# Splits at the borders of the feed-forward layers, later set-up, memory keys tile by tile, and a three-pass latent projection in MLA

### What does this kernel compute?

```python
# first stack, per layer
x = x + 0.5 * swiglu(rms_norm(x, ffn1_norm[l]), ...)
x = x + hybrid_mixer(rms_norm(x, mix_norm[l]), ...)
x = x + memory_cross_attention(rms_norm(x, cross_norm[l]), rms_norm(mem, mem_norm[l]), wq, wk, wv, wo)
x = x + 0.5 * swiglu(rms_norm(x, ffn2_norm[l]), ...)
# swiglu(h) = (silu(h @ w_gate) * (h @ w_up)) @ w_down
# MLA, its latent part
cq, ckv, k_rope = split(h @ w_in, (256, 128, 32))        # w_in is 1024 x 416
q = (rms_norm(cq, q_norm) @ w_uq); kv = (rms_norm(ckv, kv_norm) @ w_ukv); k_rope = rope(k_rope)
```

### What was edited?

Set-up: the memory's squares, exponential, logarithm, lower bounds and memory scaling move from ahead of the first feed-forward part into its blocks 2 to 8; the first gate split now stands ahead of the parts on ScalarE, the rest behind them. Borders: for f = 1, 3, 5 the last block no longer splits gate and up of the next part's block 1 between its own steps, nor the next part's down weights of block 0; they come after the block, around the norm, and after the next part's activation parts. TensorE's matmuls of block 1 wait for the high and the low part separately. Memory keys: the first key's matmuls wait for one memory tile each. MLA: `w_in` is loaded in block 2 of f = 6 rather than block 18 and split in four pieces in blocks 9, 11, 13 and 15; the latent projection becomes three fp32r passes; squares are taken from PSUM, norms and transposes go token tile by token tile, the rope key is turned and copied ahead of the latents, and the first two key/query products get banks of their own. Left out below are signals, unchanged helpers, VectorE's mirror of ScalarE's conditions, and moved bodies.

```diff
...
-                PE.wait_ge(*(gu_hi if b == 0 else gu_lo)[f, b, j])
+                PE.wait_ge(*(gu_hi if b < 2 else gu_lo)[f, b, j])
...
-                if b == 0:
+                if b < 2:
                     PE.wait_ge(*gu_lo[f, b, j])
...
+    IN_BLOCKS = (9, 11, 13, 15)
+    in_hi_t = arena_r[:, hT_parts_end + 4 * 512:hT_parts_end + 4 * 512 + KT * 416].rearrange("p (k n) -> p k n", k=KT)
...
+    def act_in_hi(ACT, c):
+        ACT.wait_ge(*loaded(("mla", "in")))
+        ACT.activation(in_hi_t[:, :, c * 104:(c + 1) * 104], in_columns(c, ring), ACTF.Copy).then_inc(*in_hi.tick(c))
+
+    def dve_in_lo(DVE, c):
+        DVE.wait_ge(*in_hi[c])
+        DVE.tensor_tensor(in_columns(c, ring_r), in_columns(c, ring), in_hi_t[:, :, c * 104:(c + 1) * 104].bitcast(F32),
...
-        act_parts(ACT, n, hT_hi)
-        if f == 0:
-            for b in range(2):
-                act_ffn_split(ACT, f, b)
+        if f > 0:
+            act_parts(ACT, n, hT_hi)
+        if f in (2, 4, 6):
+            act_dn_hi(ACT, f, 0)
...
-            if block_of(f, b + 1):
+            if follow:
+                act_gu_hi(ACT, *follow, 1)
+            if b < FB - 1:
                 if b > 0:
                     ACT.wait_ge(*dn_done[f, b - 1])
-                act_dn_hi(ACT, *block_of(f, b + 1))
+                act_dn_hi(ACT, f, b + 1)
+            if f == 6 and b in IN_BLOCKS:
+                act_in_hi(ACT, IN_BLOCKS.index(b))
+            if f == 0:
+                act_setup_later(ACT, b)
+        if block_of(f, FB):
+            for j in range(2):
+                act_gu_hi(ACT, f + 1, 1, j)
         for i in range(NT):
             act_squares(ACT, n + 1, i)
...
+        if block_of(f, FB):
+            dve_gu_lo(DVE, f + 1, 1, 0)
...
+        if block_of(f, FB) and f != 3:
+            dve_gu_lo(DVE, f + 1, 1, 1)
...
         w = (l, f"wk{n // 4}")
-        PE.wait_ge(*mem_T[l, KT - 1])
         PE.wait_ge(*loaded(w))
-        pe_project_T(PE, (l, "mk", n), weights(w, KT, 512), (n % 4) * P, P, memT, product_out[l, "mk", n])
+        pe_project_T(PE, (l, "mk", n), weights(w, KT, 512), (n % 4) * P, P, memT, product_out[l, "mk", n],
+                     ready=(lambda k: mem_T[l, k]) if n == 0 else None)
...
-        b = product_at["mla", "kq", s] = bank(PE, product_out["mla", "kq", s], LATER_BANK)
+        b = product_at["mla", "kq", s] = bank(PE, product_out["mla", "kq", s], s if s < 2 else LATER_BANK)
...
-        pe_turn(PE, n, lambda k: plain_done(n, k))
-        PE.wait_ge(*loaded(("mla", "in")))
-        for i in range(NT):
-            pe_project_N(PE, ("mla", "in", i), weights(("mla", "in"), KT, 416), 0, 416, i, hT, product_out["mla", "in", i], n)
+        pe_turn(PE, n, lambda k: h_lo[n, k])
+        PE.wait_ge(*in_lo[3])
+        w_lo = weights(("mla", "in"), KT, 416, ring_r)
+        for i in range(NT):
+            b = product_at["mla", "in", i] = bank(PE, product_out["mla", "in", i])
+            for k in range(KT):
+                PE.wait_ge(*h_lo[n, k])
+                for m, (h, w) in enumerate(((heads_hi, in_hi_t), (heads_lo, in_hi_t), (heads_hi, w_lo))):
+                    t = PE.matmul(psum[:, b, 0:416], h[:, k, i * P:(i + 1) * P], w[:, k, :], start=(k == 0 and m == 0),
+                                  stop=(k == KT - 1 and m == 2))
+            t.then_inc(*product.tick(("mla", "in", i)))
         banks = [bank(PE, latent_done(k)) for k in range(3)]
...
+        kr_bank = product_at["mla", "kr"] = bank(PE, rot_raw["mla", "kr"])
+        for i in range(NT):
+            PE.wait_ge(*kr_in[i])
+            t = PE.transpose(psum[:, kr_bank, i * P:(i + 1) * P], flat(kr_n[:, i, :, :]), ident[:, :])
+            if i == NT - 1:
+                t.then_inc(*mla_pe.tick("kr"))
+            PE.wait_ge(*latent_hat[i])
+            for k, b in enumerate(banks):
+                t = PE.transpose(psum[:, b, i * P:(i + 1) * P], ch_hat[:, i, k * P:(k + 1) * P], ident[:, :])
+                if i == NT - 1:
+                    misc_at["latent", k] = b
+                    t.then_inc(*mla_pe.tick(("latent", k)))
...
-        act_plain(ACT, n)
-        for i in range(NT):
+        act_parts(ACT, n, heads_hi)
+        for i in range(NT):
+            ACT.wait_ge(*product["mla", "in", i])
+            in_at = product_at["mla", "in", i]
+            ACT.activation(ch_hat[:, i, 0:256], psum[:, in_at, 0:256], ACTF.Square, accum_out=stat[:, 32 + 2 * i:33 + 2 * i])
+            ACT.activation(ch_hat[:, i, 256:384], psum[:, in_at, 256:384], ACTF.Square,
+                           accum_out=stat[:, 33 + 2 * i:34 + 2 * i]).then_inc(*latent_sq.tick(i))
             act_product(ACT, ("mla", "in", i), cn[:, i, :], P, 416)
...
+        act_rotate(ACT, ("mla", "kr"), P, mla_pe["kr"], ml_tmp[0])
         for k in (0, 2):
             ACT.wait_ge(*mla_pe["latent", k])
             ACT.activation(cT[:, k, :], psum[:, misc_at["latent", k], 0:S], ACTF.Copy, scale=small[:, 10 + k:11 + k]).then_inc(*latent_act.tick(k))
-        act_rotate(ACT, ("mla", "kr"), P, mla_pe["kr"], ml_tmp[0])
...
+        dve_parts(DVE, n, heads_hi, heads_lo)
+        for i in range(NT):
+            q, kv = (stat[:, 32 + 2 * i + j:33 + 2 * i + j] for j in range(2))
+            DVE.wait_ge(*latent_sq[i])
+            DVE.tensor_scalar(q, q, 1.0 / MLA_QR, EPS, ALU.mult, ALU.add)
+            DVE.tensor_scalar(kv, kv, 1.0 / MLA_KR, EPS, ALU.mult, ALU.add).then_inc(*latent_mean.tick(i))
+            DVE.wait_ge(*product_out["mla", "in", i])
+            DVE.tensor_copy(kr_n[:, i, :, :], cn[:, i, 384:416].unsqueeze(1).to_broadcast([P, 4, MLA_ROPE])).then_inc(*kr_in.tick(i))
+            DVE.wait_ge(*latent_rms[i])
+            DVE.tensor_scalar(ch_hat[:, i, 0:256], cn[:, i, 0:256], q, None, ALU.mult)
+            DVE.tensor_scalar(ch_hat[:, i, 256:384], cn[:, i, 256:384], kv, None, ALU.mult).then_inc(*latent_hat.tick(i))
         DVE.wait_ge(*mla_pe["latent", 1])
         DVE.tensor_scalar(cT[:, 1, :], psum[:, misc_at["latent", 1], 0:S], small[:, 11:12], None, ALU.mult).then_inc(*latent_dve.tick(1))
-        for i in range(NT):
...
-        ACT.wait_ge(*mem_in["mem"])
-        for i in range(NT):
-            t = ACT.activation(mem_hat[:, i, :], memraw[:, i, :], ACTF.Square, accum_out=stat[:, 16 + i:17 + i])
-        t.then_inc(*setup_act.tick("mem"))
         ACT.wait_ge(*setup_pe["gains"])
         ACT.activation(gains[:, :, :, :].rearrange("p n l k -> p (n l k)"), psum[:, misc_at["gains"], 0:P],
                        ACTF.Copy).then_inc(*setup_act.tick("gains"))
-        ACT.wait_ge(*setup_dve["less"])
-        ACT.activation(stat[:, 40:48], stat[:, 40:48], ACTF.Exp).then_inc(*setup_act.tick("exp"))
-        ACT.wait_ge(*setup_dve["lower"])
-        ACT.activation(lower[:, 3, :, :], lower[:, 3, :, :], ACTF.Ln).then_inc(*setup_act.tick("ln"))
+        ACT.wait_ge(*setup_act["gains"])
+        act_gu_hi(ACT, 0, 0, 0)
+        act_parts(ACT, 0, hT_hi)
+        act_gu_hi(ACT, 0, 0, 1)
+        act_dn_hi(ACT, 0, 0)
+        act_ffn_split(ACT, 0, 1)
+
...
+            ACT.wait_ge(*setup_dve["lower"])
+            ACT.activation(lower[:, 3, :, :], lower[:, 3, :, :], ACTF.Ln).then_inc(*setup_act.tick("ln"))
+        elif b == 6:
+            act_memory_squares(ACT)
+
...
+        DVE.wait_ge(*setup_act["gains"])
+        dve_parts(DVE, 0, hT_hi, hT_lo)
+        for b in range(2):
+            dve_ffn_split(DVE, 0, b)
+
+    def dve_setup_later(DVE, b):
+        if b == 3:
+            dve_lower_bounds(DVE)
+        elif b == 6:
+            DVE.wait_ge(*setup_act["ln"])
+        elif b == 8:
+            dve_memory(DVE)
...
-        sp_ffn(SP, 6, first_loads)
+        sp_ffn(SP, 6, first_loads, 2)
...
+        dve_gu_lo(DVE, 4, 1, 1)
         dve_ffn(DVE, 4)
...
```

More of the change, by code:

```diff
@@ L230, in program @@
     cq_hi, cq_lo = signal("cq_hi"), signal("cq_lo")
+    in_hi, in_lo = signal("in_hi"), signal("in_lo")
     ev_hi, ev_lo, qa_in = signal("ev_hi"), signal("ev_lo"), signal("qa_in", 16)
@@ L387, in block_of, with sp_ffn @@
         return (f + 1, b - FB) if f in (1, 3, 5) else None
-    def sp_ffn(SP, f, before_end=None):
+    def sp_ffn(SP, f, loads=None, at=FB - 4):
         for b in range(FB):
-            if b == FB - 4 and before_end:
-                before_end()
+            if b == at and loads:
+                loads()
             if block_of(f, b + 4):
@@ L475, in pe_down, with in_columns @@
             t.then_inc(*dn_done.tick((f, b)))
+    IN_BLOCKS = (9, 11, 13, 15)
+    in_hi_t = arena_r[:, hT_parts_end + 4 * 512:hT_parts_end + 4 * 512 + KT * 416].rearrange("p (k n) -> p k n", k=KT)
+    def in_columns(c, of):
+        return weights(("mla", "in"), KT, 416, of)[:, :, c * 104:(c + 1) * 104]
+    def act_in_hi(ACT, c):
[4 more added lines that the diff above has]
+        DVE.tensor_tensor(in_columns(c, ring_r), in_columns(c, ring), in_hi_t[:, :, c * 104:(c + 1) * 104].bitcast(F32),
+                          ALU.subtract).then_inc(*in_lo.tick(c))
     def act_ffn(ACT, f):
```

(125 more changed lines are left out.)

### What does the profiler show before the change?

One profiled execution on the slowest core, in us unless ns is written; L12 is line 12 of the kernel. 1 busy time (PEld: TensorE's weight loads), 2 busy tenths in 40 slices (PEclk: granted clock), 3 DMA queues, 4 the chain that ended last, 5 costly groups with the idle time before them and its releaser, 6 DMA issues.

```text
span 2456.3 us, 30891 instructions
## 1 busy us (share of the span) xinstructions
PE 2337.4 (95%) x12426; PEld 1910.1 (78%) x12426; DVE 1411.5 (57%) x2117; ACT 1181.4 (48%) x1944; POOL 33.7 (1%) x50
## 2 busy tenths in 40 slices
PE   7999999999999999999999899999999999989998
PEld 6888576788878885767788788786788788757886
DVE  5653874466566547654565655565656566435665
ACT  5543544455455434544554545434555455445553
POOL 0001000000000010000000000000000000000000
PEclk9999999999999999999999999999999999999999
DMA  7662432266656633323566566532466566414663
GB/s 220 193 207 98 167 103 104 104 190 187 190 167 184 193 133 137 104 103 138 159 192 184 150 194 197 167 103 99 125 203 183 154 201 185 166 35 129 202 184 111
DMA packets 446117, 383.59 MB, mean 156 GB/s; under 512 B 12557, under 2 KB 376090, under 8 KB 445850
## 3 DMA queue, kind: packets, MB, share of 16 engines
q1 hardware_dynamic: 445706, 380.58, 50.0%
q10 hardware_dynamic: 272, 1.05, 0.1%
HBM read 380.54 MB, written 1.05 MB: 155 GB/s over the span
## 4 chain that ended last, share of the span: by engine, by line
PE 89%; DVE 6%; ACT 3%; issue 1%; POOL 1%; DMA 0%; ACTq 0%
PE psum L446 27%; PE psum L469 19%; PE psum L451 14%; PE psum L718 7%; PE psum L710 7%; PE psum L572 3%; PE psum L1289 2%; PE psum L1525 2%; PE psum L679 1%; PE psum L632 1%; DVE arena_r L408 1%; PE psum L701 1%; DVE hat L283 1%; PE psum L299 1%; PE psum L892 1%
## 5 line engine op out<-in xcount | busy, mean ns | idle before, releaser
L446 PE MATMUL psum<-arena_r 128*128 128x512 f32 x2816 | 710.1, 394 | 4.5 <-ACT arena_r L403 4.5
L446 PEld LDWEIGHTS psum<-arena_r 128*128 128x128 f32 x2816 | 521.1, 190 | 108.7 <-DVE arena_r L314 8.5
L469 PE MATMUL psum<-arena_r 128*128 128x512 f32 x2112 | 513.1, 392 | 6.5 <-DVE arena_r L518 6.5
L469 PEld LDWEIGHTS psum<-arena_r 128*128 128x128 f32 x2112 | 385.2, 188 | 82.5 <-issue 9.7
L408 DVE TENSOR_TENSOR arena_r<-gu_w,arena_r 128x1024 fp32r<-128x1024 f32 x352 | 429.3, 1222 | 7.6 <-ACT arena_r L403 7.6
L486 ACT ACTIVATE arena<-psum 128x512 f32<-128x512 f32 x176 | 105.2, 597 | 626.6 <-PE psum L451 626.6
L451 PEld LDWEIGHTS psum<-arena_r 128*128 128x128 f32 x2816 | 385.2, 191 | 27.5
L511 DVE TENSOR_TENSOR arena<-psum,arena 128x512 f32<-128x512 f32 x176 | 121.7, 691 | 493.6 <-ACT arena L486 493.3
L451 PE MATMUL psum<-arena_r 128*128 128x256 f32 x2816 | 393.4, 283 | 0.0
L403 ACT ACTIVATE arena_r<-gu_w 128x1024 fp32r<-128x1024 f32 x352 | 368.7, 1051 | 0.0
L419 DVE TENSOR_TENSOR arena_r<-dn_w,arena_r 128x1024 fp32r<-128x1024 f32 x176 | 214.5, 1219 | 3.5 <-ACT arena_r L414 3.5
(11 more groups left out here) (290 smaller groups left out, 2201.1 us busy)
## 6 DMA issues: line engine op xcount, KB each, us to landing
gu_w<-in_ffn_w_gate SPq DMA_DIRECT2D x176, 512.0 KB, 4.0
gu_w<-in_ffn_w_up SPq DMA_DIRECT2D x176, 512.0 KB, 5.4
dn_w<-in_ffn_w_down SPq DMA_DIRECT2D x176, 512.0 KB, 5.9
ring<-in_w_in SPq DMA_DIRECT2D x14, 2048.0 KB, 8.5
ring<-in_cross_wk SPq DMA_DIRECT2D x4, 2048.0 KB, 9.7
ring<-in_cross_wv SPq DMA_DIRECT2D x4, 2048.0 KB, 8.0
ring<-in_w_out SPq DMA_DIRECT2D x4, 2048.0 KB, 8.9
ring<-in_cross_wq SPq DMA_DIRECT2D x4, 2048.0 KB, 7.7
```

Of the source, the lines that this page charges most:

```text
L446: PE.matmul(psum[:, g, :], gu_hi_t[:, s, j, k * P:(k + 1) * P], flat(hT_parts[:, k, :, :]), start=(k == 0), stop=False, skip_group_check=True)
L469: t = PE.matmul(psum[:, ACC[2 * i + half], :], l[:, s, i * P:(i + 1) * P], r[:, s, half * 512:(half + 1) * 512], start=(b == 0 and p == 0) ...
```

### What were the times without the change?

| | before |
|---|---|
| median of 3 runs | 2458.39 us (2457.13 to 2459.66) |
| profiled execution, time / span | 2457.57 us / 2456.3 us |
| mean granted clock of TensorE | 0.984 of full speed |
| busy share of the span: PE, VectorE, ScalarE, GpSimd | 95%, 57%, 48%, 1% |
| chain that ended last: PE, VectorE, ScalarE | 89%, 6%, 3% |
| mean rate of HBM reads and writes | 155 GB/s |

### Did it help?

Run time went down by 0.85%.

The changed kernel takes 2435.96 us (median; 2434.94 to 2439.82) against 2459.02 us before (2457.13 to 2459.88): 23.1 us less, a ratio of 0.9915 with a 95% interval of 0.9903 to 0.9926. The profiled execution has a span of 2433.6 us against 2456.3, at a mean granted clock of 0.988 of full speed against 0.984.

What follows compares the result with a forecast made beforehand. TensorE was taken to bound the feed-forward parts, with gains where it waits: set-up 5.3, memory keys 4.8, borders 2.1 and MLA 7.5 sum to 19.7 us, so 2458.4 becomes 2438.7 us, range 2433 to 2446.

Steps and rivals of the forecast that it cites:

- the gain lies where TensorE waits: Whole kernel: no TensorE work added in the feed-forward parts, so gains lie at set-up, borders, memory keys and MLA's latent part.
- set-up: Before the first feed-forward part: memory and lower-bound work moved away, so TensorE's first block starts 5.3 us earlier than 21.72 us.
- memory keys, two layers: First key's matmuls run along with the tile copies instead of waiting for all eight (2.92 us): 2.4 us per layer, 4.8 in all.
- three borders: Ends of feed-forward parts: residual additions end 0.9 us earlier, less 0.2 for a split: 0.7 each, 2.1 us in all.
- MLA's latent part: Projection and stages up to key/query: 2.8 us from fp32r passes, 4.7 from tile-wise norms, transposes, copies and rope key; 7.5 us.
- a quarter of half: Memory keys: the first key's matmuls, given as that share of 14.08 us (3.5 us), run along with the tile copies.
- The strongest way to be slower: Set-up work, projection split and early load overrun three blocks, 8.3 us each: 25 us lost against 19.7, giving 2464 us; slower 0.02.

### Why was the prediction right?

The kernel was forecast at 2438.7 us (2433 to 2446), 19.7 us faster, and took 2435.96, 23.1 us faster. The claim that the gain lies where TensorE waits held, but no term of the sum came out at its size. Set-up was put too high and the other three too low, so that part of the total's closeness is luck:

| part | forecast, us | lead won there between the two traces, us | returned when put back alone (medians), us |
|---|---|---|---|
| set-up | 5.3 | 2.1 | 4.0 |
| memory keys, two layers | 4.8 | 7.9 | 6.5 |
| three borders | 2.1 | 3.4 | 3.4 |
| MLA's latent part | 7.5 | 10.2 | 9.8 |
| sum | 19.7 | 23.6 | 23.7 |

The lead is how much earlier the same matmuls of the changed kernel start; 0.9 us of the 23.6 is lost again in other stages, and 22.7 is left at the end. Executions of one kernel differ by several microseconds, so that the medians add up to nearly the whole gain is no proof that the parts share nothing; for the set-up, where the trace with the old set-up says 1.7 us and the median 4.0, its worth stays open between these.

**The main cause is MLA's latent part.** With it alone put back the kernel takes 2445.72 us: 9.8 of the 23.1 us return. The prediction gave it 7.5: 2.8 for three fp32r passes in place of a plain float32 projection, and 4.7 for norms, transposes and copies that go token tile by token tile. The traces show 12.48 to 9.55 us for the projection (2.9, less 0.8 lost in the transposes ahead of it, which took 2.73 us instead of 1.93) and 8.75 to 3.73 us from its end to the key/query stage (5.0). With the plain projection put into the new order the first returned and the second stayed at 3.73 us, so of these two stretches the larger gain is order, not arithmetic. The rest was not in the sum: by the second key/query product the lead has grown by another 2.2 us, and by 0.8 us more up to f = 7. Of the 2.2, 0.95 us appears between the first two key/query products, which got banks of their own, and 0.6 us in the rope products (1.72 to 1.10 us), where the granted clock rose. How much of this the three passes bring by keeping the clock up was not settled: with the plain projection in the new order four executions took 2434.49 to 2443.02 us, and in the slowest 3.9 us were lost behind the projection, at a lower clock.

**Memory keys: mechanism right, size too small.** The wait for one tile instead of eight was put at 2.4 us in each of two layers, 4.8 in all (the words "a quarter of half" were a slip: the 3.5 us, one key of four, are a quarter of the 14.08 us). The first key starts after one copy of 0.37 us instead of eight of 2.92, about 2.5 us per layer as forecast. Left out was TensorE's clock, which can fall during the keys; with all eight tiles awaited again the kernel took 2442.49 us, 6.5 us more. Between turning the memory tiles and the first key TensorE stood still for 3.24 us before the change and 0.78 us after it. The matmuls of the first four keys took 16.98 us in the second layer before, at 0.50 of full clock for the first 5.9 us and at full clock then, and 16.86 and 15.77 us when the wait was put back; one by one, 14.05 us in both layers of each trace. The Trainium skill, in "TensorE: Matmul & The Clock Gate", section "HAM oscillation", says that waits between groups of matmuls can take the clock back to half rate. These traces agree as to the cause; that it struck one layer of one execution and both of another is theirs alone.

**Set-up: the step that failed.** "I put the first block 5.3 us earlier." The first matmul did start 5.4 us earlier (21.72 to 16.32), and near 14 us for the first weights was right (14.14), though what lands then are the up weights: the split of a block's gate weights waits for both, and the gate weights were there at 12.4 us. Left out was that the weights of block 2 are only asked for once block 0's splits have emptied their buffer: they were issued at 21.22 us, only 2.8 us earlier than before (24.04), and landed at 27.3 (the gate weights alone at 25.6; no run lets the split go by these). ScalarE, which executes in order, stood in front of their split with block 0's gate behind it, and TensorE waited 2.46 us; the down matmuls then took 4.35 us instead of 2.75, at a granted clock of 0.51 from 32.16 to 35.10 us. The first part ended 2.1 us earlier, not 5.3. When ScalarE and VectorE finish block 0 before they turn to those weights, the kernel takes 2432.38 us, 3.6 us less than the change as it was made: the weights land only 0.3 us sooner, but with the other order nothing on TensorE's path waits for them. The forecast also had the first block start at low clock still. Before, its first two groups of eight 512-column matmuls took 3.75 and 2.07 us; after, the first took 3.15 us, the pace of the parts on VectorE (3.23), and the second already 1.84 from start to start, as later ones do. On the same path the first gate loads a table for 1.28 us. The Trainium skill, in "ScalarE: Activation LUTs", section "What ACT_TABLE_LOAD costs", gives 1.283 us for a load and adds a drain of about 1.38 us. The trace agrees with the load and shows no drain: the load starts 0.02 us after the split before it, and the gate 0.02 us after the load.

**Borders.** The forecast was 2.1 us, from residual additions that no longer stand behind two splits. The mechanism held: after the change only the second token tile's two additions stand behind the last down matmuls. With the old splits put back the trace loses 0.9, 1.3 and 0.7 us at the three borders, about 3, and the median 3.4.

**The strongest way to be slower did not come.** Forecast as the way to lose was that the late set-up and the early load and split of MLA's projection weights push three blocks past their time. From the third block on, the lead stays the same to 0.1 us through the whole of f = 0 and of f = 6, where that work went. The weight stream did bind, but in block 0, behind whose early start only the weights of blocks 0 and 1 had been loaded.

### What carries over to other kernels?

What a border between stages costs is largely a matter of order: finish the current block's own chain before turning an in-order engine to the next block's weights, and let every consumer wait for a tile, not for the set. When a start is moved forward, follow the weight stream for two more blocks: the first load that depends on a freed buffer becomes the new limit. A short standstill of TensorE ahead of a long run of matmuls can cost as much again in clock as in waiting: here up to 2.9 us beside 2.5, or nothing.

### What did the runs show of the hardware that was not expected?

The clock's loss comes and goes between executions of like work: the same memory-key matmuls behind the same standstill of 3.2 us took 14.08 us in one layer and 16.98 in the other of one execution, and 16.86 and 15.77 in another. With plain float32 for the latent projection, four executions of one kernel lay between 2434.49 and 2443.02 us, and the profiled one (2443.02) ran MLA's later stages at a granted clock of 0.94 to 0.98 where the changed kernel has 1.00. One to two microseconds in a single execution of this kernel are therefore no evidence. The same lines' starts in two traces, compared stretch by stretch, tell more, but only in the stretches that an edit touches and where the granted clock agrees: with block 0 reordered the trace was 4.3 us ahead after the first block and 1.4 us at the end, with no other line of the kernel changed.
